# LayerNorms of a two-layer decoder cut by token tile and laid between the other tile's matmuls

### Which function is being tuned?

```python
x = layer_norm(x, ln0_g, ln0_b)
for i in range(DEPTH):
    h = x @ w_in[i]                      # conv, GLA and MLA inputs, and three gates of 1024
    y_a = short_gated_conv(a_b, a_c, a_x, w_conv[i])
    y_b = gla_chunked(gq, gk, gv, log_a, g_r, gla_norm_g[i])   # ends in rms_norm(o) * silu(r)
    y_c = mla(...)                       # causal attention, 4 heads
    merged = (sigmoid(gt_a) * (y_a @ wb[:512]) + sigmoid(gt_b) * (y_b @ wb[512:1024])
              + sigmoid(gt_c) * (y_c @ wb[1024:]))
    x = layer_norm(DN_ALPHA * x + merged @ w_o[i], ln1_g[i], ln1_b[i])
    y_m = hier_moe(x, ...)               # top-1 group, top-2 of its 8 experts; 64 SwiGLU experts
    x = layer_norm(DN_ALPHA * x + y_m, ln2_g[i], ln2_b[i])
    ple = sigmoid(x @ w_ple_gate[i] + b_ple_gate[i]) * (p[i] @ w_ple_up[i])
    x = layer_norm(DN_ALPHA * x + ple, ln3_g[i], ln3_b[i])
```

### What was edited?

Every LayerNorm is done tile by tile. The output projection and the gate of the layer input run as four quarters (tile, half of the columns) of 16 matmul records each, and the transposes of tile 0 sit in the middle of a quarter of the other tile. The first jobs of a layer are `lat` and `gr` by tile, with the transposes of tile 1 between them; `gr` was a late job, and `ax` takes its old place ahead of `pT0` and `glao`. `yacc` begins as ALPHA * x, written by ScalarE, so the statistics of the second LayerNorm are taken from `yacc` itself. The overfull pass moves ahead of the last four groups and has landing semaphores of its own. Both layers are unrolled, and at the start x is loaded in two tiles, ahead of the weights, with a semaphore apart from that of the positions.

```diff
-JOBS = ["xT_lo", "xT_hi", "lat", "gqk", ..., "ac", "gr", "pT0", "pT1", "glao", "ax", "yc", "ybT"]
+JOBS = ["xT0_lo", "xT0_hi", "xT1_lo", "xT1_hi", "lat", "gr", "gqk", ..., "ac", "ax", "pT0", "pT1", "glao", "yc", "ybT"]
-IDLE = {"third LayerNorm": 10, "xT": 2, "x1T": 2, "router": 4, "first P": 2, "hidden": 4,
-        "second LayerNorm": 10, "x2T": 2}
+IDLE = {"first LayerNorm": 6, "router": 4, "first P": 2, "hidden": 4, "second LayerNorm": 6}
...
# SyncE
+            sp.wait_ge(pre[0], 16)
+            for L in range(DEPTH):
...
-                with sp.Fori(0, GROUPS) as s:
+                with sp.Fori(0, MID) as s:
...
                 with sp.Else():
                     for i in range(RING):
-                        q = MOE0 + 12 * (GROUPS - 1) + i
-                        sp.wait_ge(landed[q % RING], L * (16 * TURNS) + (16 * (q // RING + 1) + early(q)))
-                        alone(sp)
-                    for i in range(RING):
-                        sp.sem_inc(landed[i], 16 * (ALLG - GROUPS))
+                        sp.sem_inc(over_landed[i], 16 * OVERG)
+                for s in range(MID, GROUPS):
+                    load_group(L * PER_LAYER + 12 * (s + OVERG), [L * NE + s * 4 + j for j in range(4)], landed)
...
# TensorE
+            def transposes_of_x(prefix, rnd, L, t):
+                for n, part in enumerate(("lo", "hi")):
+                    name = f"{prefix}{t}_{part}"
+                    start_job(name, L)
+                    if n == 0:
+                        pe.wait_ge(x_ready, xT_turn(L, rnd, t) + 1)
+                    for kk in range(4):
+                        k = 4 * n + kk
+                        ins = pe.transpose(half(name, 0)[:, kk * 128:kk * 128 + 128],
+                                           x[:, t, k * 128:k * 128 + 128], ident[:, :])
...
+                    end_job(name, ins)
+            def tm_quarter(name, unit_names, lhsT, L, t, n, between=None):
+                start_job(name, L)
+                for k in range(K):
...
+                    ins = mm(half(name, 0), lhsT[:, k, 128 * t:128 * t + 128], w[:, k % 2, n * 512:n * 512 + 512],
+                             start=(k == 0), stop=(k == K - 1))
...
+                    if between is not None and k == K // 2 - 1:
+                        between()
+                end_job(name, ins)
...
+                tm_tile("lat", ("lat0", "lat1"), L, LAT, 0)
+                transposes_of_x("xT", 0, L, 1)
+                tm_tile("gr", ("gr0", "gr1"), L, 512, 0)
+                wait_xT("xT", L, 1)
+                tm_tile("lat", ("lat0", "lat1"), L, LAT, 1)
+                tm_tile("gr", ("gr0", "gr1"), L, 512, 1)
                 fm("gqk", ("gqk0", "gqk1"), L, rhs=xT)
...
                 fm("ac", ("ac0", "ac1"), L, rhs=xT)
-                tm("gr", ("gr0", "gr1"), L, 512)
+                fm("ax", ("ax0", "ax1"), L, rhs=xT)
...
                 end_job("glao", ins)
-
-                fm("ax", ("ax0", "ax1"), L, rhs=xT)
...
-                tm_pair(("wo0", "wo1"), [f"wo_{i}" for i in range(4)], merged)
+                tm_quarter("wo00", wo, merged, L, 0, 0)
+                tm_quarter("wo01", wo, merged, L, 0, 1)
+                tm_quarter("wo10", wo, merged, L, 1, 0)
+                tm_quarter("wo11", wo, merged, L, 1, 1, lambda: transposes_of_x("x1T", 1, L, 0))
+                pe_release(5)
+                logits(0)
+                ple_up(0, 0)
+                ple_up(0, 1)
+                transposes_of_x("x1T", 1, L, 1)
+                ple_up(1, 0)
+                logits(1)
+                ple_up(1, 1)
...
-                transposes_of_x("x2T_lo", "x2T_hi", 2, L, idle=IDLE["second LayerNorm"])
-                wait_xT(2, L, "pg0", IDLE["x2T"])
-                tm_pair(("pg0", "pg1"), [f"pgw{i}" for i in range(4)], xT)
+                keep_clock(half("x2T0_lo", 0).rearrange("p (a n) -> p a n", a=4), IDLE["second LayerNorm"])
+                transposes_of_x("x2T", 2, L, 0)
+                tm_quarter("pg00", pgw, xT, L, 0, 0, lambda: transposes_of_x("x2T", 2, L, 1))
+                tm_quarter("pg01", pgw, xT, L, 0, 1)
+                tm_quarter("pg10", pgw, xT, L, 1, 0)
+                tm_quarter("pg11", pgw, xT, L, 1, 1,
+                           (lambda: transposes_of_x("xT", 0, L + 1, 0)) if L + 1 < DEPTH else None)
...
# ScalarE
+                for t in range(T):
+                    ins = act.mul(yacc[:, t, :], x[:, t, :], ALPHA)
+                ins.then_inc(ev["yacc_ready"], 1)
...
# VectorE: the normalisation of glao now stands behind the convolution's products
-                for t in range(T):
-                    ins = dve.scalar_tensor_tensor(x[:, t, :], x[:, t, :], ALPHA, yacc[:, t, :], ALU.mult, ALU.add)
+                for t in range(T):
+                    for h in range(2):
+                        ln_stats(yacc, t, h)
+                    moments(t)
+                normalise_x(yacc, L, "ln2", 0)
+                normalise_x(yacc, L, "ln2", 1)
...
+                ple(0, 0)
+                ple(0, 1)
+                moments(0)
+                normalise_x(x, L, "ln3", 0)
+                ple(1, 0)
...
+                ple(1, 1)
+                moments(1)
+                normalise_x(x, L, "ln3", 1)
```

More of the change, by code:

```diff
@@ L67 @@
         JOBS += [f"gate_{_b}{_h}", f"br_{_b}{_h}"]
-JOBS += ["wo0", "wo1", "pTr", "pu0", "x1T_lo", "x1T_hi", "logit", "pu1", "rank", "x2T_lo", "x2T_hi", "pg0", "pg1"]
-JOBS_OF = [len(JOBS[p::4]) for p in range(4)]
-UNITS = ["lat0", "lat1", "gqk0", "gqk1", "gv0", "gv1", "uq", "ukv", "ab0", "ab1", "ac0", "ac1", "gr0", "gr1",
+JOBS += ["pTr", "wo00", "wo01", "wo10", "wo11", "x1T0_lo", "x1T0_hi", "logit", "pu0", "x1T1_lo", "x1T1_hi",
+         "none", "pu1", "rank"]
+while len(JOBS) % 4:
+    JOBS.append("none")
+JOBS += ["x2T0_lo", "x2T0_hi", "x2T1_lo", "x2T1_hi", "pg00", "pg01", "pg10", "pg11"]
+JOBS_OF = [len([j for j in JOBS[p::4] if j != "none"]) for p in range(4)]
+UNITS = ["lat0", "lat1", "gr0", "gr1", "gqk0", "gqk1", "gv0", "gv1", "uq", "ukv", "ab0", "ab1", "ac0", "ac1",
          "ax0", "ax1"]
@@ L244, in build @@
         landed = [sem(f"landed{i}") for i in range(RING)]
+        over_landed = [sem(f"over_landed{i}") for i in range(RING)]
         ring_free = sem("ring_free")
@@ L278, in job @@
             n = JOBS.index(name)
-            return n % 4, n // 4
+            return n % 4, len([j for j in JOBS[n % 4:n:4] if j != "none"])
         def pair(name):
@@ L365, in small_loads @@
[L365 to L368, removed]
@@ L404, in _, with load_group @@
                         rows_unit(q, L, a["w_ple_up"], 0, 2, 0, D)
-                def load_group(base, experts):
+                def load_group(base, experts, arrived):
                     n = 0
@@ L557, in fm, with tm_tile @@
                 pe_release(len(units))
+            def tm_tile(name, units, L, ncols, t):
+                if t == 0:
+                    for un in units:
+                        wait_unit(pe, un, L)
+                    start_job(name, L)
+                w = [unit(un)[:, 0:4 * ncols].rearrange("p (k n) -> p k n", k=4) for un in units]
+                for k in range(K):
+                    ins = mm(half(name, t)[:, 0:ncols], xT[:, k, 128 * t:128 * t + 128], w[k // 4][:, k % 4, :],
+                             start=(k == 0), stop=(k == K - 1))
+                    if k == 0:
+                        flush(ins)
+                if t == T - 1:
+                    end_job(name, ins)
+                    pe_release(len(units))
             def tm(name, units, L, ncols):
[L560 to L563, removed]
                 for t in range(T):
[L565 to L571, removed]
+                    tm_tile(name, units, L, ncols, t)
             pending = [0]
@@ L605, in transposes_of_x, with wait_xT @@
+                        if kk == 0:
+                            flush(ins)
                     end_job(name, ins)
-            def wait_xT(rnd, L, first, idle):
-                start_job(first, L)
-                keep_clock(half(first, 0).rearrange("p (a n) -> p a n", a=4), idle)
+            def wait_xT(prefix, L, t):
                 for part in ("lo", "hi"):
-                    wait_read(pe, ("xT_", "x1T_", "x2T_")[rnd] + part, L)
+                    wait_read(pe, f"{prefix}{t}_{part}", L)
@@ new lines, in tm_quarter @@
+            def tm_quarter(name, unit_names, lhsT, L, t, n, between=None):
+                start_job(name, L)
+                for k in range(K):
+                    if (t, n) == (0, 0) and k % 2 == 0:
+                        wait_unit(pe, unit_names[k // 2], L)
+                    w = unit(unit_names[k // 2]).rearrange("p (k n) -> p k n", k=2)
+                    ins = mm(half(name, 0), lhsT[:, k, 128 * t:128 * t + 128], w[:, k % 2, n * 512:n * 512 + 512],
+                             start=(k == 0), stop=(k == K - 1))
+                    if k == 0:
+                        flush(ins)
+                    if between is not None and k == K // 2 - 1:
```

(205 more changed lines are left out.)

347 lines of the change are left out of this document (132 added, 215 removed).

### What did one profiled run look like?

How to read it: one execution, slowest core, us unless ns; L and a number is a source line. 1 busy time by engine, 2 the same in 40 slices (tenths; PEclk the granted TensorE clock), 3 DMA queues, 4 the chain that set the end, 5 groups by cost and what they waited for, 6 DMA issues and landing times.

```text
span 1725.1 us, 24051 instructions
## 1 busy us (share of the span) xinstructions
PE 1413.4 (82%) x9475; PEld 900.4 (52%) x9475; DVE 375.8 (22%) x752; ACT 269.0 (16%) x409; POOL 22.8 (1%) x79
## 2 busy tenths in 40 slices
PE   7999999877777777767999999997777777686785
PEld 3678886444434343433457788844443434343442
DVE  3222011511111111112433110114111111111134
ACT  1211000211111111111113200003111111121110
POOL 1000000000000000000000000000000000000000
PEclk9999999998989999989999999999899999898898
DMA  9532444389999999996844234334999999999970
GB/s 322 177 123 98 149 149 148 146 335 421 421 422 421 422 422 422 422 422 278 302 159 147 98 122 147 131 148 172 421 421 422 422 422 421 422 422 422 422 282 32
DMA packets 105010, 503.66 MB, mean 292 GB/s; under 512 B 15042, under 2 KB 18036, under 8 KB 54900
## 3 DMA queue, kind: packets, MB, share of 16 engines
q1 hardware_dynamic: 104228, 500.70, 72.4%
q10 hardware_dynamic: 720, 2.11, 0.3%
HBM read 501.73 MB, written 1.05 MB: 291 GB/s over the span
## 4 chain that ended last, share of the span: by engine, by line
PE 61%; DMA 29%; DVE 3%; ACT 3%; issue 2%; SPq 0%; POOL 0%; DVEq 0%; ACTq 0%; POOLq 0%
DMA ring<-in_w_down 29%; PE ps L552 16%; PE ps L979 10%; PE ps L861 7%; PE ps L839 5%; PE ps L989 5%; PE ps L566 5%; PE ps L957 4%; PE ps L944 4%; PE ps L588 2%; ACT scratch L1159 2%; PE ps L602 1%; DMA scratch<-in_ln 1%; DVE xT L1255 1%; DVE x L1205 0%
## 5 line engine op out<-in xcount | busy, mean ns | idle before, releaser
L957 PE MATMUL ps<-ring,scratch 128*32 128x256 f32 x4096 | 243.4, 391 | 69.3 <-DMA ring<-in_w_up 46.5
L552 PE MATMUL ps<-xT,ring 128*128 128x256 f32 x1280 | 279.7, 379 | 0.0
L552 PEld LDWEIGHTS ps<-xT,ring 128*128 128x128 f32 x1280 | 242.7, 190 | 33.7 <-issue 1.1
L979 PE MATMUL ps<-ring,scratch 128*32 128x512 f32 x1024 | 166.1, 807 | 108.5 <-DMA ring<-in_w_down 105.6
L957 PEld LDWEIGHTS ps<-ring,scratch 128*32 128x32 f32 x4096 | 156.7, 113 | 148.2 <-issue 77.5
L1594 DVE TENSOR_TENSOR scratch<-scratch,ps 128x1024 f32<-128x1024 f32 x64 | 78.1, 1221 | 405.0 <-PE ps L989 405.0
L979 PEld LDWEIGHTS ps<-ring,scratch 128*32 128x32 f32 x1024 | 44.2, 141 | 212.8 <-issue 212.8
L989 PE MATMUL ps<-scratch 128*128 128x512 f32 x256 | 118.4, 605 | 36.9 <-ACT scratch L1159 36.9
L944 PEld LDWEIGHTS ps<-scratch 128*128 128x128 f32 x1024 | 120.1, 193 | 15.9 <-issue 15.6
L944 PE MATMUL ps<-scratch 128*128 128x128 f32 x1024 | 120.1, 276 | 0.0
L989 PEld LDWEIGHTS ps<-scratch 128*128 128x128 f32 x256 | 46.0, 189 | 112.7 <-ACT scratch L1159 66.8
(11 more groups left out here) (247 smaller groups left out, 842.9 us busy)
## 6 DMA issues: line engine op xcount, KB each, us to landing
ring<-in_w_gate SPq DMA_DIRECT2D x128, 1024.0 KB, 13.9
ring<-in_w_up SPq DMA_DIRECT2D x128, 1024.0 KB, 18.3
ring<-in_w_down SPq DMA_DIRECT2D x128, 1024.0 KB, 16.7
ring<-in_w_in SPq DMA_DIRECT2D x48, 1024.0 KB, 6.9
ring<-in_w_br SPq DMA_DIRECT2D x12, 1024.0 KB, 6.0
ring<-in_w_o SPq DMA_DIRECT2D x8, 1024.0 KB, 4.9
ring<-in_w_ple_gate SPq DMA_DIRECT2D x8, 1024.0 KB, 8.1
ring<-in_ln SPq DMA_DIRECT2D x6, 1024.0 KB, 13.8
```

The costliest lines, as they stand in the source:

```text
L552: ins = mm(out[:, m * SEQ:m * SEQ + SEQ], w[k // per][:, k % per, m * 128:m * 128 + 128], rhs[:, k, :], start=(k == 0), stop=(k == nk - 1))
L957: ins = mm(ps[32 * j:32 * j + 32, 2, i * 256:i * 256 + 256], xgT[:, k, 32 * j:32 * j + 32], w[j][:, k, :], start=(k == 0), stop=(k == K - 1))
L979: ins = mm(ps[32 * j:32 * j + 32, 4 + n, :], hT[:, c, 32 * j:32 * j + 32], w[j][:, c, n * 512:n * 512 + 512], start=(c == 0), stop=(c == 1))
```

### How fast was the old version?

| what | value |
|---|---|
| median of three runs | 1726.51 us |
| profiled execution, span | 1725.1 us |
| PE busy | 1413.4 us (82%) |
| DVE busy / ACT busy | 375.8 us (22%) / 269.0 us (16%) |
| chain that ended last | PE 61%, DMA 29% (all of it `ring<-in_w_down`), DVE 3%, ACT 3% |
| DMA, whole span | 503.66 MB, mean 292 GB/s |
| 365 to 780 us (experts, layer 1) | PE 302.05 us busy, clock 0.91, DMA share 1.01, 422 GB/s |
| 26.5 to 119.2 us (projections, layer 1) | PE 92.07 us busy of 92.70, DMA share 0.52 |
| 314.4 to 343.5 us (LayerNorm 1, router) | PE 23.03, DVE 20.97, ACT 11.79 us busy |

### What did the forecast say?

The prediction took TensorE in the projections and the weight stream in the experts as the bounds; 1726.5 - 56 for the joints + 12 for the moved `ax` = 1682.5, taken as 1684 us, between 1667 and 1703.

### Faster or slower?

The kernel needs nearly the same time, 0.42% less.

The changed kernel takes 1717.3 us (median of five runs, 1716.67 to 1720.87) against 1726.4 us (1724.0 to 1727.92) for the kernel before in the same comparison. The ratio is 0.9958, with a 95% interval of 0.9946 to 0.9971. It is faster by 0.4%, where 1684 us was predicted.

The account below looks back on a forecast made before the run.

Parts of the forecast that it names:

- The joints between the stretches: Start, LayerNorms 1 to 3 and the end, all taken to be on the path; together minus 56 us.
- the moved `ax`: Attention's product alone covers the GLA norm: TensorE idles some 4 us, clock costs some 2; plus 6 per layer, 12 together.
- the expert stream keeps its bytes and rate: Weight stream in the experts: bytes and rate unchanged, with no term in the sum.
- no wait for the overfull branch: In LayerNorm 2: one of the savings within its minus 5.5 us per layer, given no size of its own.
- The rival in the prediction: Short idles lower TensorE's clock through the quarters, unrolled code is fetched during weight streaming: 1735 us; slower by over 0.2%: 0.03.
- Start: Before the first projection, 26.5 us: x loaded by tile ahead of the weights brings some 13, minus 13.
- LayerNorm 1 with the router: 29.1 us: one tile's chain instead of two, tile 0 hidden, earlier exponential; minus 8 us in each layer.
- LayerNorm 2 and 3 between the layers: LayerNorm 2 (15.8 us): minus 5.5 per layer; LayerNorm 3 between layers (14.8 us): covered but for some 4, minus 10.
- The end: Last 19.5 us of the kernel: only one quarter's chain is left, minus 6.5; LayerNorm 2's minus 5.5 stated separately.

### Why was the prediction wrong?

**The outcome and its main cause.** The changed kernel took 1717.3 us against 1726.4, a gain of 9 where some 42 had been forecast. The joints between the stretches gave what was expected (46.7 us outside the experts, the cost of the moved `ax` taken off, where the terms make 44.5); the two expert stretches, which had been held constant, grew by 20.1 and 16.3 us. The cause is the count of free slots of the ring through which all weights stream. SyncE issues a load when a running count of released slots has reached the load's number. When the overfull pass is skipped, its 48 loads must be added to that count, and TensorE does this in its own `Else`. With that `Else` at the end of the layer the addition came after all 16 groups. Moved ahead of the last four groups, it became a barrier inside the stream: SyncE may not load anything of group 12 until TensorE has finished group 11, although the slots are empty. SyncE waited 32.3 us for that one instruction, and in 20 us the DMA engines moved 49 GB/s (layer 1) and 92 GB/s (layer 2) instead of 421. With the addition made by SyncE itself and nothing else changed, those windows show 420 and 419 GB/s and the kernel took 1687.4 us.

**The step that failed: "the expert stream keeps its bytes and rate".** The bytes stayed, the rate didn't. That sentence carried 943 us of the span (468.8 and 474.6) and gave no reason beyond itself. Both halves could be read: the diff has the loads of the last four groups numbered 48 further (`12 * (s + OVERG)`), and `(ring_free, 12)` stood unchanged in TensorE's `Else`. Of the branch the prediction counted only a wait that goes, "no wait for the overfull branch" in the second LayerNorm, and with the pass put back at the end that proved worth 0.9 us (10.0 us in place of 9.1). The wait that remained, and got new neighbours, stood at 0 us in the sum. It measured 33 us by the DMA windows and 29.9 us when undone.

**The rival in the prediction named another cause.** It spoke of short idles that let the clock fall through the quarters, and of code fetched while the weights stream. The 30 us came back with the quarters and the unrolled code left as they were. The mean granted clock was 0.927 to 0.932 in the changed kernel and 0.932 to 0.937 in the one with the count repaired; it was 0.943 to 0.946 with the pass put back at the end and the fillers of the expert loop back too, and that kernel took no less, 1685.6 us. With eight straight groups in place of four the kernel took 1713.6 us, no more than with four. TensorE's idle ahead of the expert gathers for which the profile shows no cause did grow, from 0.0 us before to 22.0 us, but it was 30.3 us in the repaired kernel, and the longer stop at the branch, 4.79 us in place of 2.06, was there too.

**Start, said to give 13 us: gave 9.4.** The first projection began at 17.14 us. The order of the loads worked: VectorE's statistics of x began at 4.6 us, before at 11.4. But tile 0, normalised at 9.46 us, waited for filler matmuls until 13.5 us, and TensorE then idled 2.60 us ahead of the projection. The first 16 matmul records behind that idle took 7.88 us, where the same 16 take 6.01 in layer 2, right behind the gate product.

**LayerNorm 1 with the router, said to give 8 us a layer: gave 9.3 in layer 1 and 9.2 in layer 2,** from 29.1 to 19.8 us and from 28.8 to 19.6. One tile's chain remained, as expected.

**LayerNorm 2 and 3 between the layers, said to give 15.5 us (5.5 and 10): gave 19.8.** LayerNorm 2 gave 6.5, the gate product with LayerNorm 3 13.3. The gate product continues straight into the first projection of the next layer, so not even the 4 us that were to stay uncovered are left. The end, with the last LayerNorm 2 in it, was said to give 12 us and gave 13.4.

**The moved `ax`, said to cost 6 us a layer: right in kind, and 5.2 and 5.4 us in size.** TensorE idled 3.8 us for the GLA norm, and the next 64 matmul records took 14.48 and 15.50 us in the two layers instead of 13.81. With `ax` put back on top of the repaired count, the kernel took 1675.2 us, 12.2 less, and 9.8 less between the profiled executions; 5.2 and 5.4 are what the two layers give there, up to their first expert group.

**The sum without the failed step.** The joint terms add up to 56.5 us and not to 56, which is nothing beside the miss. 1684 was predicted; with the count repaired and all else as changed, 1687.4 us was measured. That closeness is partly luck: the start gave 3.6 us less than said, LayerNorm 2 and 3 between the layers 4.3 us more, and the expert stretches of the repaired kernel are still 4.5 and 0.9 us longer than before.

### What carries over to other kernels?

When a conditional block moves in a pipeline of counted semaphores, look at the side that is normally skipped: every count it hands over in bulk can be a barrier for whoever waits for a later number, and who adds it matters as much as when. Let the engine that waits for the count add it itself when it takes the same branch. And a stretch that a prediction holds constant deserves the same look as the ones that change, the more so the longer it is: here one sentence on 943 us outweighed the careful terms on the 150 us of the joints.

### What did the runs show of the hardware?

A stop of TensorE of a few microseconds hardly hurt the stream here, as loads were outstanding. At the turn of the loop over the experts, layer 1 of the changed kernel, TensorE halts twice, and the DMA engines go on. The first rows are of the chain that ended last ("issue" is time in which TensorE waited for nothing that the profile shows), the last row is the window:

```profile
446.36 2.57 issue
448.93 2.72 PE ps L950 x22
451.64 2.83 issue
454.47 2.52 PE ps L950 x10
```

```profile
443.00:463.00 20.00, 13.83 (x134) 9.75 (x136) 3.46 (x4) 2.78 (x3) 0.00 (x0) 0.91 1.01 418
```

They moved 418 GB/s in those 20 us; around a halt of 4.79 us at the branch of the kernel with the count repaired, it was 397 against 422 in the kernel before, 1.2 us of transfers. In the whole run the idle time of TensorE's matmuls ahead of the gathers of line 950 put down to issue rose from 0.0 us (before) to 22.0 us, and to 30.3 us in the kernel with the count repaired, which is 30 us faster. With the pass put back at the end it was 13.3 us. The instruction queue q8 moved 1.44 MB in place of 0.69. The Trainium skill, "Runtime: NRT & Kernel Launch", section "Instruction fetch mechanics", says that a taken branch to a target outside the fetched window forces a fetch before execution goes on; the halts at the loop's turn and behind the branch agree with that, but no run here isolates it. Why there is more of it after unrolling the layers stays open.

An idle of TensorE of 2.2 to 3.8 us was followed by a few microseconds of matmuls at the lower granted clock (0.5 is 1.2 GHz, 1 is 2.4 GHz), and its length didn't tell how many. In the kernel before, the output projection stands behind an idle of 2.87 us in both layers. In layer 1 the granted clock was 0.58 over its first 4.0 us and 1.00 over the next 4.0, and it took 29.4 us; in layer 2 it was 0.50 over the first 4.2 us and 0.76 over the next 4.0, and it took 30.7 us. In the changed kernel the first gate behind an idle of 3.8 us took 14.5 us in layer 1 and 15.5 us in layer 2.
